# Router pipeline of a retention, mLSTM and product-key expert layer: scores in halves, an earlier spread of keys, projections two blocks ahead

## Chip, cores and metric

The kernel runs on one core of one Trainium2 chip. The metric is the device time of one execution in microseconds (us), the median of several runs. Lower is better.

## The reference, cut to what matters

The layer mixes 1,024 tokens of width 1,024, adds the result to its input, and then sends each token through a product-key expert layer. The part that the change touches is this:

```python
# mixing: one decay per head and chunk, and exp(-m) as a floor of the denominator
c_mem = decay[..., None, None] * c_mem + einsum('bhs,bhsk,bhsv->bhkv', w, k_c, v_c)
den = maximum(abs(einsum('bhlk,bhk->bhl', q_c, n_mem)), exp(-m_new)[..., None])
...
x = x + y @ w_out                              # output projection and residual add
xn = rms_norm(x, norm2_g)
# router: 8 heads, two halves of a query, 128 keys each
q = (xn @ wq).reshape(t, 8, 2, 128)
sub = einsum('thpd,hpnd->thpn', q, keys)
s_top, i_top = top_k(sub, 16)                  # 16 lists of 128 scores per token
cand = s_top[:, :, 0, :, None] + s_top[:, :, 1, None, :]
best, flat = top_k(cand, 16)
expert = i1 * 128 + i2                         # looked up in i_top by flat
gates = softmax(best)
```

## The kernel before

The kernel has four stages, one after the other with a barrier between them: mixing, router, a stage that builds gate tables (`pair_stage`), and the experts. All work is in float32, in 8 blocks of 128 tokens. Each stage gives every engine its own program, written by hand; semaphores order them. `name_done` and the like are counts, and `wait_ge(e["x1_done"], b)` waits until the count is at least b. An engine runs its program strictly in order.

**Mixing** (`mix_stage`). TensorE's `body(b)` makes the projections of block b from the loaded weights. Between them stand small products; among them L646 turns the input weights, and L648 spreads four values of each of the four heads (`cat`, two decays and two floors) over all 128 partitions, with one product per head against a table `select` that holds ones in one row. VectorE reads both (L415 to L418). ScalarE makes `cat` at L320 and L321. POOL does the two final sums of the rotation (`rotate`) and stores y.

**Router** (`router_stage`). For block b the steps are these.

- TensorE projects y by `w_out` into two PSUM banks (`project`, L887). `out_of(b)` gives banks 0 and 1, and banks 6 and 7 for block 1 alone.
- VectorE adds the result to x (`residual`, L953, which raises `x1_done` to b + 1). ScalarE sums the squares and VectorE scales into `xh` (`norm`, L965, `xh_done`).
- TensorE transposes `xh` into banks 0 and 1 (L896), ScalarE copies that into `x2T` (L830, L831).
- TensorE multiplies by `wq`, 16 tiles of queries, four to a bank in banks 2 to 5 (L903). ScalarE copies each bank (L839). TensorE multiplies the copies by the keys, 16 tiles of scores in the same banks (L912). ScalarE copies each bank into `sub` (L846), and each copy raises `sub_copied` by one, so four per block.
- VectorE's `body(b)` takes the top 16 of 16 lists, eight lists at a time (L972 to L982), then, for the blocks that need it, makes the low part of `xt` (L996), then does `residual(b + 2)`, the top 16 of the pair sums, `norm(b + 2)`, and decodes the chosen places. The decoding needs copies of the keys' indices in `tree`, which ScalarE writes (L854); VectorE waits for them at L1046. In blocks 3 to 7 ("dense") the picks go to `picked`, which TensorE transposes in bank 6 two blocks later (`pairs`, L920).

TensorE's turn for block b + 1 comes after the scores of block b. It transposes block b + 1, projects block b + 2, and then makes the queries and the scores of block b + 1. ScalarE's turn copies the transposes, does its part of `norm`, copies the queries, and only then does the exponential of block b (L852), the spread of keys (L854) and the copies of the scores. SP loads y and x and stores the sums; POOL stores `xh`.

Of the kernel before, what the change touches and what calls it, by code (L numbers as in the profile page):

```python
# [16 lines left out]
ALU = mybir.AluOpType  # L17
# [47 lines left out]
def mix_stage(nc, io, y_dram, weights, ident, out_banks, ahead):  # L65
# [14 lines left out]
    with ExitStack() as ctx:  # L80
# [8 lines left out]
        def sem(name):  # L89
# [41 lines left out]
        small = sb("small", [H, 24])  # L131
        cat = sb("cat", [H, 4])
        wtok = wv[:, :, :, P]
        bc = sb("bc", [P, H, 4])
# [24 lines left out]
        names = ("ss_done eps_done xs_done xT_ready hT_done gates_ready gsb_done mx_ready mx_copied conv_done "  # L159
                 "conv_exp cT_done gateT_ready gate_read gate_abs gate_log gate_diff gate_exp w_ready w_copied "  # L160
                 "rq_ready q_parts qr_done rk_ready k_parts kr_done rv_ready v_copied mv_ready v1_copied "
# [85 lines left out]
        @block.gpsimd  # L247
        def _(pool):
            nc.gpsimd.memset(mxb[:, :, :], 0.0).then_inc(zeroed, 1)
            nc.gpsimd.memset(S[:, :, :], 0.0).then_inc(zeroed, 1)  # L250
            nc.gpsimd.memset(C[:, :, :], 0.0).then_inc(zeroed, 1)
            nc.gpsimd.memset(m_seq[:, :], 0.0).then_inc(zeroed, 1)

            def rotate(b):

                for name, r in (("q", qr), ("k", kr)):
                    pool.wait_ge(e[name + "_parts"], b + 1)
                    nc.gpsimd.tensor_tensor(r[:, :, 0:64], rot[:, 0, :, :], rot[:, 1, :, :], ALU.subtract)
                    nc.gpsimd.tensor_tensor(r[:, :, 64:128], rot[:, 2, :, :], rot[:, 3, :, :], ALU.add).then_inc(
                        e[name + "r_done"], 1)  # L260

            def store(b):
                pool.wait_ge(e["ym_done"], b + 1)
                pool.dma_start(y_dram[bass.ds(b, 1), :, :].rearrange("a p n -> p (a n)"),
                               yT[:, :, :].rearrange("p h t -> p (h t)")).then_inc(y_stored, 16)

            rotate(0)
            with pool.Fori(1, NB) as b:
                rotate(b)
                store(b - 1)  # L270
            store(NB - 1)
            pool.wait_ge(y_stored, 16 * NB)
# [80 lines left out]
        def _(dve):  # L353
# [176 lines left out]

            dve.wait_ge(zeroed, 4)
            eps(0)
# [8 lines left out]
        def _(pe):  # L541
# [40 lines left out]
            def body(b, front=True, tail=True):  # L582
# [57 lines left out]
                if front:  # L640
                    by_token(b, P0, "mv", MV, "k_parts")
                    pe.wait_ge(loaded["tables"], 16 * TABLES)
                    if tail:
                        pe.wait_ge(e["hm_done"], b)
                    pe.wait_ge(e["gate_exp"], b + 1)
                    tp(sm_w, gates[:, 2, :], ident[0:H, 0:H])  # L646
                    for h in range(H):
                        last = mm(sm_bc[:, 4 * h:4 * h + 4], select[:, h, :], cat[:, :], start=True, stop=True)  # L648
                    last.then_inc(e["w_ready"], 1)
                    by_channel(b, P1, "rg", RG, "v_copied")  # L650
# [60 lines left out]
def router_stage(nc, io, weights, ident, y_dram, x1_dram, xn_dram, blocks, xt_hi, xt_lo, expert, gate, pair_t,  # L711
# [13 lines left out]
    with ExitStack() as ctx:  # L725
# [52 lines left out]
        @block.sync  # L778
        def _(sp):
            def fetch_y(b):  # L780
                sp.dma_start(yT[:, :, :],
                             y_dram[bass.ds(b, 1), :, :].rearrange("a p (h t) -> p (a h) t", t=P)).then_inc(ld["y"], 16)

            def turn(b, more=True):
                sp.wait_ge(e["x1_done"], b)
                if more:
                    fetch_y(b)
                sp.dma_start(x1_dram[bass.ts(b - 1, P), :], xin[:, :]).then_inc(ld["x1"], 16)

# [5 lines left out]
            for b in range(1, 3):  # L795
                turn(b, more=False)
            with sp.Fori(3, NB) as b:
                turn(b)
            sp.wait_ge(e["x1_done"], NB)
            sp.dma_start(x1_dram[T - P:, :], xin[:, :]).then_inc(ld["x1"], 16)  # L800
            sp.wait_ge(ld["x1"], 16 * NB)
# [10 lines left out]
        def _(act):  # L812
# [13 lines left out]

            def front(b, dense, more=True, pairs_of=None):

                act.wait_ge(e["xT_ready"], b + 1)
                nc.scalar.copy(x2T[:, 0:4, :], hv(banks[0]))  # L830
                nc.scalar.copy(x2T[:, 4:8, :], hv(banks[1])).then_inc(e["xT_copied"], 1)  # L831
# [5 lines left out]
                for i in range(4):  # L837
                    act.wait_ge(q_ready[i], b + 1)
                    nc.scalar.copy(qT[:, 4 * i:4 * i + 4, :], hv(banks[2 + i])).then_inc(q_copied[i], 1)  # L839
                    if i == 1 and pairs_of is not None:  # L840
                        pairs(pairs_of)

            def scores(b):
                for i in range(4):
                    act.wait_ge(s_ready[i], b + 1)
                    nc.scalar.copy(sub[:, i, :], banks[2 + i][:, :]).then_inc(e["sub_copied"], 1)  # L846

            def body(b, next_dense, more=True, last=False, pairs_of=None):
                if not last:
                    front(b + 1, next_dense, more, pairs_of)  # L850
                act.wait_ge(e["best_done"], b + 1)
# [4 lines left out]
                if not last:  # L856
                    scores(b + 1)

# [4 lines left out]
            front(0, False)  # L863
            scores(0)
            with act.Fori(0, gathered - 1) as b:
# [11 lines left out]
        def _(pe):  # L877
            mm, tp = nc.tensor.matmul, nc.tensor.transpose

            def project(b):  # L880

                by_block = x2T if isinstance(b, int) and b == 1 else yT
                if by_block is yT:
                    pe.wait_ge(ld["y"], 16 * b - 16)
                for n, bank in enumerate(out_of(b)):
                    for k in range(KC):
# [3 lines left out]

            def front(b, more=True, pairs_of=None):
# [9 lines left out]
                for j in range(J):  # L901
                    for k in range(KC):
                        last = mm(hv(banks[2 + j // 4])[:, j % 4, :], wq[:, k, j * P:(j + 1) * P], x2T[:, k, :],  # L903
                                  start=(k == 0), stop=(k == KC - 1))
                    if j % 4 == 3:
                        last.then_inc(q_ready[j // 4], 1)
                    if j == 7 and pairs_of is not None:
                        pairs(pairs_of)
                for j in range(J):
                    if j % 4 == 0:  # L910
                        pe.wait_ge(q_copied[j // 4], b + 1)
                    last = mm(hv(banks[2 + j // 4])[:, j % 4, :], qT[:, j, :], by_key(keysT, j), start=True, stop=True)  # L912
                    if j % 4 == 3:
                        last.then_inc(s_ready[j // 4], 1)

# [17 lines left out]
            pe.wait_ge(e["sub_copied"], 4 * gathered + 4)  # L933
            front(gathered + 1)
            with pe.Fori(gathered + 1, NB - 2) as b:
                pe.wait_ge(e["sub_copied"], 4 * b + 4)
                front(b + 1, pairs_of=b - 1)
            pe.wait_ge(e["sub_copied"], 4 * (NB - 2) + 4)
            front(NB - 1, more=False, pairs_of=NB - 3)
            pairs(NB - 2)  # L940
# [3 lines left out]
        def _(dve):  # L944
# [845 lines left out]
```

## Time and profile before

| | |
|---|---|
| time, median of 3 runs | 3207.62 us (3204.42 to 3210.51) |
| time of the profiled execution | 3207.2 us |
| its span, first to last instruction | 3205.5 us |
| mean granted clock of TensorE | 0.969 |
| TensorE busy | 2991.8 us, 93% |
| VectorE busy | 2639.0 us, 82% |
| mixing | 0 to some 572 us |
| router | some 576 to 1022 us |
| later stages | 1024 us to the end |

A share of busy time is a mean over stages with different limits, so the stages have to be read one by one. In the rows, PE is TensorE's matmuls, PEld its weight loads, DVE is VectorE, ACT ScalarE, POOL GpSimd. A float32 product shows as two records. PEclk is the granted clock as a share of 2.4 GHz.

### The profile page before, as it was taken

To read this page: it belongs to the slowest core of one execution; us is meant where nothing else is said; L and a number is where in the kernel's file an instruction comes from. 1 tells how busy PE (TensorE), PEld (TensorE's weight loads), DVE (VectorE), ACT (ScalarE), POOL (GpSimd) and SP (SyncE) were. 2 spreads that over 40 slices of the span, in tenths; PEclk is the share of its full clock that TensorE was granted. 3 is DMA by queue.
4 is the path that set the end of the run, shared out by engine and by line. 5 is a ranking of instruction groups with operands and counts; after the bars stand their busy time and mean duration, and the time that the engine had idled before them with its cause. 6 is when DMAs were issued, how large, how long until landed. Compare 5 with 4: busy or idle time off the path is not lost.

```text
span 3205.5 us, 49215 instructions
## 1 busy us (share of the span) xinstructions
PE 2991.8 (93%) x18047; PEld 2610.9 (81%) x18047; DVE 2639.0 (82%) x4941; ACT 902.7 (28%) x1364; POOL 988.5 (31%) x824
## 2 busy tenths in 40 slices
PE   8999999899992786799999999999999999999998
PEld 6766776687882785699999999999999999999997
DVE  3565565278789885699999999999999999999974
ACT  3223331222222774222222222222222222222222
POOL 0000000000000000455455555555555555555510
PEclk9999999999996888899999999999999999999999
DMA  6000015111100467898899889898989999898951
GB/s 228 20 20 25 23 49 177 53 47 33 53 14 1 117 197 236 311 328 315 314 328 322 318 327 339 315 327 312 330 316 328 333 322 325 310 329 317 323 187 67
DMA packets 282902, 692.07 MB, mean 216 GB/s; under 512 B 26664, under 2 KB 111916, under 8 KB 282800
## 3 DMA queue, kind: packets, MB, share of 16 engines
q0 software_dynamic: 112896, 411.09, 36.9%
q1 hardware_dynamic: 151488, 264.21, 22.9%
q10 hardware_dynamic: 18416, 15.73, 1.5%
q8 instruction: 25, 0.41, 0.1%
q14 instruction: 77, 0.63, 0.1%
HBM read 632.23 MB, written 58.72 MB: 216 GB/s over the span
## 4 chain that ended last, share of the span: by engine, by line
PE 60%; DVE 5%; DMA 2%; issue 1%; DVEq 0%; ACT 0%; SPq 0%; ACTq 0%
PE pj L1411 28%; PE ob L1430 27%; PE tr L1401 3%; PE gb L1197 2%; DVE second L1178 2%; DVE first L1174 1%; DMA gate_scratch<-whole 1%; DMA raw<-in_peer_down 1%; DVE xg L1582 0%; DVE fine L1156 0%; DVE xo L1611 0%; DVE coarse L1160 0%; DVE xo L1703 0%; DVE dt_lo L1587 0%; DVE s_lo L1602 0%
## 5 line engine op out<-in xcount | busy, mean ns | idle before, releaser
L1376 POOL DMA_INDIRECT ring<-in_peer_down,rows x384 | 474.5, 1236 | 843.5 <-issue 449.6
L1376 POOL DMA_INDIRECT ring<-in_peer_up,rows x384 | 480.4, 1251 | 348.0 <-DVE xg L1582 160.6
L1582 DVE SCALAR_TENSOR_TENSOR xg<-ring,weight,xg 128x1024 f32<-128x1024 f32 x384 | 493.4, 1285 | 20.9 <-DVE xg L1582 0.9
L1430 PE MATMUL ob<-up_hi,s_hi 128*128 128x512 f32 x1280 | 499.8, 390 | 0.8 <-DVE xo L1611 0.7
L1430 PE MATMUL ob<-up_lo,s_hi 128*128 128x512 f32 x1280 | 499.2, 390 | 0.0
L1430 PE MATMUL ob<-up_hi,s_lo 128*128 128x512 f32 x1280 | 498.1, 389 | 0.0
L1411 PE MATMUL pj<-xt_hi,dt_hi 128*128 128x320 f32 x2048 | 477.9, 314 | 0.0
L1411 PE MATMUL pj<-xt_lo,dt_hi 128*128 128x320 f32 x2048 | 466.8, 309 | 0.0
L1411 PE MATMUL pj<-xt_hi,dt_lo 128*128 128x320 f32 x2048 | 466.7, 309 | 0.0
L1575 DVE SCALAR_TENSOR_TENSOR ring<-ring,xng 128x1024 f32<-128x1024 f32 x384 | 454.5, 1219 | 0.0
L1611 DVE TENSOR_TENSOR xo<-ob,xo 128x1024 f32<-128x1024 f32 x320 | 389.1, 1219 | 31.4 <-PE ob L1430 30.9
L1411 PEld LDWEIGHTS pj<-xt_lo,dt_hi 128*128 128x128 f32 x2048 | 342.8, 188 | 0.0
L1411 PEld LDWEIGHTS pj<-xt_hi,dt_lo 128*128 128x128 f32 x2048 | 342.6, 188 | 0.0
L1411 PEld LDWEIGHTS pj<-xt_hi,dt_hi 128*128 128x128 f32 x2048 | 339.1, 188 | 0.2 <-issue 0.2
L1430 PEld LDWEIGHTS ob<-up_hi,s_hi 128*128 128x128 f32 x1280 | 240.3, 188 | 51.4 <-DVE xo L1611 6.8
L1430 PEld LDWEIGHTS ob<-up_lo,s_hi 128*128 128x128 f32 x1280 | 240.3, 188 | 50.1
L1430 PEld LDWEIGHTS ob<-up_hi,s_lo 128*128 128x128 f32 x1280 | 240.3, 188 | 44.5
L1462 ACT CAST dt_hi<-tr 128x1024 fp32r<-128x1024 f32 x129 | 131.2, 1017 | 485.6 <-PE tr L1401 465.6
L903 PEld LDWEIGHTS pb<-ahead_y,weights 128*128 128x128 f32 x2048 | 230.0, 192 | 5.7 <-issue 2.9
L903 PE MATMUL pb<-ahead_y,weights 128*128 128x128 f32 x2048 | 230.7, 275 | 2.3 <-ACT ahead_y L831 2.3
L550 PE MATMUL out<-weights,hT 128*128 128x512 f32 x512 | 225.4, 594 | 0.0
L1467 ACT ACTIVATE pr<-pj 128x640 f32<-128x640 f32 x128 | 90.5, 707 | 441.7 <-PE pj L1411 441.7
(264 smaller groups left out, 3878.2 us busy)
## 6 DMA issues: line engine op xcount, KB each, us to landing
raw<-in_peer_down SPq DMA_DIRECT2D x129, 512.0 KB, 9.3
upr<-in_peer_up SPq DMA_DIRECT2D x128, 512.0 KB, 7.6
gw<-gate_scratch SPq DMA_DIRECT2D x128, 320.0 KB, 5.9
gate_scratch<-whole SPq DMA_DIRECT2D x4, 8192.0 KB, 28.0
weights<-in_w_in SPq DMA_DIRECT2D x7, 2048.0 KB, 14.8
weights<-in_peer_wq SPq DMA_DIRECT2D x4, 2048.0 KB, 8.0
gate_scratch<-whole ACTq DMA_DIRECT2D x1, 8192.0 KB, 34.9
ring<-in_peer_down,rows POOLq DMA_INDIRECT x384, 7.1
```

Of the source, the lines that this page charges most:

```text
L550: last = mm(bk[:, :], hT[:, k, :], w_in[:, k, col:col + W], start=(k == 0), stop=(k == KC - 1))
L903: last = mm(hv(banks[2 + j // 4])[:, j % 4, :], wq[:, k, j * P:(j + 1) * P], x2T[:, k, :], start=(k == 0), stop=(k == KC - 1))
L1178: V.tensor_tensor(second[i][:, :, :], iota[:, :].unsqueeze(1).broadcast_to([P, BY_DVE, P]), pair_t[:, 1, at].unsqueeze(2).broadcast_to([P, ...
L1376: nc.gpsimd.indirect_dma_start(buf[:, :], None, table, bass.IndirectOffsetOnAxis(ap=index, axis=0)).then_inc(arrived, 16)
L1401: last = tp(TR[:, k, :], raw[j][:, k * P:(k + 1) * P], ident[:, :])
L1411: last = mm(PB[:, i, 0:TD // 2], a[j][:, k, :], x[:, k, i * TD // 2:(i + 1) * TD // 2], start=(k == 0 and n == 0), stop=(k == KC - 1 and n ...
L1430: last = mm(OB[(par + tb) % 2][:, d], a[turn][j][:, tok], u[turn][j][:, d], start=(n == 0), stop=(n == 5))
L1462: A.copy(dt_hi[j][:, :, :], TR[:, :, :]).then_inc(hi_done[j], 1)
L1467: A.activation(halves(pr[j]), PB[:, :, 0:TD // 2], ACT.Gelu).then_inc(gelu_d[j].sem, 1)
L1575: V.scalar_tensor_tensor(slot, slot, 1.0, xng[:, :], ALU.mult, ALU.mult, accum_out=act_in[:, k:k + 1]).then_inc(read.sem, 1)
L1582: V.scalar_tensor_tensor(xg[:, :], slot, weight[:, k:k + 1], xg[:, :], ALU.mult, ALU.add).then_inc(read.sem, 1)
L1611: V.tensor_tensor(xo[:, tb, :], OB[(par + tb) % 2][:, :], xo[:, tb, :], ALU.add).then_inc(adds.sem, 1)
```

## The change

It has these parts.

- Mixing: a new tile `spread` holds `cat` on the diagonal of the heads, made by POOL (`diagonal`); one product with a matrix of ones replaces the four of L648.
- Router, scores in halves: TensorE makes two banks of queries and their scores, with one tile of the next bank between them, then the rest. VectorE starts its first eight lists when two of the four banks are copied.
- The spread of the keys stands ahead of the query copies in ScalarE's turn.
- The projection in TensorE's turn for block b is that of block b + 2, where it was that of b + 1, and it waits for `x1_done`. SP's loads of y move with it.
- The transposes of blocks 1 to 7 go to banks 6 and 7.

```diff
+        spread = sb("spread", [H, H, 4])
+        ones = sb("ones", [H, P])
...
+            nc.gpsimd.memset(ones[:, :], 1.0).then_inc(zeroed, 1)
...
+            def diagonal(b):
+                pool.wait_ge(loaded["tables"], 16 * TABLES)
+                pool.wait_ge(e["gate_exp"], b + 1)
+                nc.gpsimd.tensor_tensor(spread[:, :, :], select[:, :, 0:4],
+                                        cat[:, :].unsqueeze(1).broadcast_to([H, H, 4]), ALU.mult).then_inc(
+                                            e["spread_done"], 1)
+
             rotate(0)
+            diagonal(0)
             with pool.Fori(1, NB) as b:
                 rotate(b)
+                diagonal(b)
                 store(b - 1)
...
-            dve.wait_ge(zeroed, 4)
+            dve.wait_ge(zeroed, 5)
...
                     tp(sm_w, gates[:, 2, :], ident[0:H, 0:H])
-                    for h in range(H):
-                        last = mm(sm_bc[:, 4 * h:4 * h + 4], select[:, h, :], cat[:, :], start=True, stop=True)
-                    last.then_inc(e["w_ready"], 1)
+                    pe.wait_ge(e["spread_done"], b + 1)
+                    mm(sm_bc, ones[:, :], spread[:, :, :].rearrange("p h c -> p (h c)"), start=True,
+                       stop=True).then_inc(e["w_ready"], 1)
...
+        turned = lambda b: banks[0:2] if isinstance(b, int) and b == 0 else banks[6:8]
...
-            def turn(b, more=True):
+            def turn(b, ahead_of=True):
                 sp.wait_ge(e["x1_done"], b)
-                if more:
-                    fetch_y(b)
                 sp.dma_start(x1_dram[bass.ts(b - 1, P), :], xin[:, :]).then_inc(ld["x1"], 16)
 
                 sp.wait_ge(ld["x1"], 16 * b)
                 sp.wait_ge(e["xh_done"], b)
                 sp.dma_start(xin[:, :], io["x"][bass.ts(b, P), :]).then_inc(ld["x"], 16)
+                if ahead_of:
+                    sp.wait_ge(e["out_ready"], b)
+                    fetch_y(b + 1)
...
+            def queries_and_scores(b, pairs_of=None):
+                for part in range(2):
+                    for i in (2 * part, 2 * part + 1):
+                        act.wait_ge(q_ready[i], b + 1)
+                        nc.scalar.copy(qT[:, 4 * i:4 * i + 4, :], hv(banks[2 + i])).then_inc(q_copied[i], 1)
+                    if part == 0 and pairs_of is not None:
                         pairs(pairs_of)
+                    for i in (2 * part, 2 * part + 1):
+                        act.wait_ge(s_ready[i], b + 1)
+                        nc.scalar.copy(sub[:, i, :], banks[2 + i][:, :]).then_inc(e["sub_copied"], 1)
 
             def body(b, next_dense, more=True, last=False, pairs_of=None):
                 if not last:
-                    front(b + 1, next_dense, more, pairs_of)
+                    front(b + 1, next_dense, more)
                 act.wait_ge(e["best_done"], b + 1)
                 nc.scalar.activation(soft[:, 1, :, :], soft[:, 0, :, :], ACT.Exp).then_inc(e["exp_done"], 1)
                 for s in range(2):
                     spread = nc.scalar.copy(by_pick(tree[:, s, :, :]), keys_of(s, 0))
                 spread.then_inc(e["spread"], 1)
                 if not last:
-                    scores(b + 1)
+                    queries_and_scores(b + 1, pairs_of)
...
                 if by_block is yT:
                     pe.wait_ge(ld["y"], 16 * b - 16)
+                    pe.wait_ge(e["x1_done"], b)
...
+            def front(b, more=True, pairs_of=None, pairs_before=0):
+
+                first = isinstance(b, int) and b == 0
                 pe.wait_ge(e["xh_done"], b + 1)
+                if not (isinstance(pairs_before, int) and pairs_before == 0):
+                    pe.wait_ge(e["pair_copied"], pairs_before + 1)
                 for k in range(KC):
-                    last = tp(hv(banks[k // 4])[:, k % 4, :], xh[:, k * P:(k + 1) * P], ident[:, :])
+                    last = tp(hv(turned(b)[k // 4])[:, k % 4, :], xh[:, k * P:(k + 1) * P], ident[:, :])
                 last.then_inc(e["xT_ready"], 1)
+                if first:
+                    pe.wait_ge(e["xT_copied"], 1)
+                if more:
+                    project(b + 2)
                 pe.wait_ge(e["xT_copied"], b + 1)
-                if more and not (isinstance(b, int) and b == 0):
-                    project(b + 1)
...
+                if not first:
+                    pe.wait_ge(e["sub_copied"], 4 * b)
...
+                queries(range(0, 8))
+                if pairs_of is not None:
+                    pairs(pairs_of)
+                scores(0)
+                queries((8,))
+                scores(1)
+                queries(range(9, 16))
+                scores(2)
+                scores(3)
...
-            with pe.Fori(0, gathered) as b:
-                pe.wait_ge(e["sub_copied"], 4 * b + 4)
+            with pe.Fori(0, gathered + 1) as b:
                 front(b + 1)
...
+            front(gathered + 2, pairs_of=gathered, pairs_before=0)
+            front(NB - 2, more=False, pairs_of=NB - 4, pairs_before=NB - 4 - gathered)
+            front(NB - 1, more=False, pairs_of=NB - 3, pairs_before=NB - 3 - gathered)
             pairs(NB - 2)
             pairs(NB - 1)
...
             def body(b, dense, next_dense, more=True, last=False):
                 step = Chain(dve, e["dve_step"])
-                dve.wait_ge(e["sub_copied"], 4 * b + 4)
+                dve.wait_ge(e["sub_copied"], 4 * b + 2)
                 V.tensor_copy(spare[:, 0:1], iota[:, 0:1])
                 for j0 in range(0, J, 8):
+                    if j0 > 0:
+                        dve.wait_ge(e["sub_copied"], 4 * b + 4)
+                        V.tensor_copy(spare[:, 0:1], iota[:, 0:1])
```

`queries(js)` makes the query tiles js as before, and `scores(i)` waits for `q_copied[i]` and makes the four score tiles of bank i.

## Rows read from the trace of the kernel before

**Rows 1.** Windows, one of mixing, one of the router: stretch, length, busy, PEclk, DMA, GB/s.
```profile
125.00:190.00 65.00, 63.30 (x375) 46.21 (x374) 39.33 (x96) 20.11 (x38) 3.60 (x5) 1.00 0.07 24
...
674.00:723.00 49.00, 46.53 (x324) 38.46 (x323) 41.88 (x232) 11.37 (x19) 0.53 (x1) 1.00 0.13 43
```

**Rows 2.** Timeline of TensorE in mixing: start, duration, line, shapes, count.
```profile
119.68 1.03 PE L648 MATMUL bank<-cat,select 4*128 4x4 f32 x8
120.64 7.41 PE L560 MATMUL out<-hT,weights 128*128 128x128 f32 x64
```

**Rows 3.** Timeline of ScalarE in the same block, and POOL's line L259.
```profile
113.83 0.19 ACT L321 ACTIVATE cat<-small 4x2 f32<-4x2 f32 x1
...
L259 POOL TENSOR_TENSOR kr<-rot x8: 770/771/773, 43.1 to 506.2; 128x256 f32<-128x256 f32 x8
```

**Rows 4.** Waits of the router stage, 575 to 1030 us: total, times, longest.
```profile
DVE digit_f L1046 <- ACT hit L854: 44.0, 6, 12.4
```

**Rows 5.** Timeline of TensorE in the router, turn 2 and the next projections.
```profile
682.04 13.99 PE L887 MATMUL out<-weights,ahead_yT 128*128 128x512 f32 x32 [1.25 <-ACT ahead_y L831]
695.87 28.75 PE L903 MATMUL pb<-ahead_y,weights 128*128 128x128 f32 x256
724.45 3.74 PE L912 MATMUL pb<-weights,pqT 128*128 128x128 f32 x32
729.41 1.09 PE L896 MATMUL out<-ident,xh 128*128 128x128 f32 x8 [1.22 <-ACT weights L846]
731.74 15.69 PE L887 MATMUL out<-weights,ahead_yT 128*128 128x512 f32 x32 [1.25 <-ACT ahead_y L831]
747.27 28.75 PE L903 MATMUL pb<-ahead_y,weights 128*128 128x128 f32 x256
```

**Rows 6.** Timeline of VectorE in the router, the marks of its bodies.
```profile
629.89 0.15 DVE L988 COPY hit<-ahead_iota 128x1 f32<-128x1 f32 x1 [27.74 <-ACT weights L846]
...
639.83 1.65 DVE L972 MAX8 top<-weights 128x8 f32<-128x128 f32 x8
...
649.89 1.29 DVE L953 TENSOR_TENSOR ahead_xin<-out,ahead_xin 128x512 f32<-128x512 f32 x2 [0.22 <-DVE top_i L982]
...
661.19 0.29 DVE L1019 CAST top_f<-top_i 128x256 f32<-128x256 uint32 x1
...
686.73 0.15 DVE L988 COPY hit<-ahead_iota 128x1 f32<-128x1 f32 x1 [0.49 <-issue]
...
706.74 1.29 DVE L953 TENSOR_TENSOR ahead_xin<-out,ahead_xin 128x512 f32<-128x512 f32 x2 [0.22 <-DVE top_i L982]
...
755.81 1.23 DVE L996 TENSOR_TENSOR xt_lo<-ahead_y,xt_hi 128x1024 fp32r<-128x1024 f32 x1
...
889.91 0.15 DVE L988 COPY hit<-ahead_iota 128x1 f32<-128x1 f32 x1 [0.35 <-issue]
...
933.31 0.29 DVE L1046 TENSOR_SCALAR digit_f<-top_i 128x256 uint32<-128x256 uint32 x1 [6.78 <-ACT hit L854]
...
941.05 0.15 DVE L988 COPY hit<-ahead_iota 128x1 f32<-128x1 f32 x1
...
982.08 0.14 DVE L988 COPY hit<-ahead_iota 128x1 f32<-128x1 f32 x1
...
1021.77 0.29 DVE L1065 TENSOR_TENSOR picked<-soft,sums 128x128 f32<-128x128 f32 x1
```

**Rows 7.** Timeline of ScalarE in the router: spread of block 1, scores of block 2.
```profile
725.35 1.98 ACT L854 COPY hit<-top_f 128x1024 f32<-128x1024 f32 x2
727.23 2.05 ACT L846 COPY weights<-pb 128x512 f32<-128x512 f32 x4
```

**Rows 8.** Windows at the router's two ends, columns as in rows 1.
```profile
970.00:974.00 4.00, 0.21 (x2) 0.02 (x1) 3.59 (x16) 3.21 (x6) 0.00 (x0) 1.00 0.00 0
974.00:982.00 8.00, 0.00 (x0) 0.00 (x0) 7.55 (x15) 0.93 (x2) 0.00 (x0) 0.53 0.00 0
576.00:582.00 6.00, 5.58 (x19) 4.48 (x20) 1.44 (x4) 3.64 (x7) 0.00 (x0) 0.51 0.50 178
```

More of the change, by code:

```diff
@@ L159, in mix_stage @@
         names = ("ss_done eps_done xs_done xT_ready hT_done gates_ready gsb_done mx_ready mx_copied conv_done "
-                 "conv_exp cT_done gateT_ready gate_read gate_abs gate_log gate_diff gate_exp w_ready w_copied "
+                 "conv_exp cT_done gateT_ready gate_read gate_abs gate_log gate_diff gate_exp spread_done w_ready w_copied "
                  "rq_ready q_parts qr_done rk_ready k_parts kr_done rv_ready v_copied mv_ready v1_copied "
@@ L792, in turn @@
                 sp.dma_start(xin[:, :], io["x"][bass.ts(b, P), :]).then_inc(ld["x"], 16)
+                if ahead_of:
+                    sp.wait_ge(e["out_ready"], b)
+                    fetch_y(b + 1)
             fetch_y(2)
-            for b in range(1, 3):
-                turn(b, more=False)
-            with sp.Fori(3, NB) as b:
+            turn(1, ahead_of=False)
+            with sp.Fori(2, NB - 1) as b:
                 turn(b)
+            turn(NB - 1, ahead_of=False)
             sp.wait_ge(e["x1_done"], NB)
@@ L825, in pairs, with front @@
                     e["pair_copied"], 1)
-            def front(b, dense, more=True, pairs_of=None):
+            def front(b, dense, more=True):
                 act.wait_ge(e["xT_ready"], b + 1)
-                nc.scalar.copy(x2T[:, 0:4, :], hv(banks[0]))
-                nc.scalar.copy(x2T[:, 4:8, :], hv(banks[1])).then_inc(e["xT_copied"], 1)
+                nc.scalar.copy(x2T[:, 0:4, :], hv(turned(b)[0]))
+                nc.scalar.copy(x2T[:, 4:8, :], hv(turned(b)[1])).then_inc(e["xT_copied"], 1)
                 if dense:
@@ L836, in front @@
                     norm(b + 1)
[L837 to L840, printed above, removed]
+            def queries_and_scores(b, pairs_of=None):
[4 more added lines that the diff above has]
+                    if part == 0 and pairs_of is not None:
                         pairs(pairs_of)
[L843 to L846, printed above, removed]
+                    for i in (2 * part, 2 * part + 1):
+                        act.wait_ge(s_ready[i], b + 1)
+                        nc.scalar.copy(sub[:, i, :], banks[2 + i][:, :]).then_inc(e["sub_copied"], 1)
             def body(b, next_dense, more=True, last=False, pairs_of=None):
                 if not last:
-                    front(b + 1, next_dense, more, pairs_of)
+                    front(b + 1, next_dense, more)
                 act.wait_ge(e["best_done"], b + 1)
@@ L863, in _ @@
             front(0, False)
-            scores(0)
+            queries_and_scores(0)
             with act.Fori(0, gathered - 1) as b:
@@ L889, in project @@
                 last.then_inc(e["out_ready"], 1)
-            def front(b, more=True, pairs_of=None):
+            def front(b, more=True, pairs_of=None, pairs_before=0):
+                first = isinstance(b, int) and b == 0
                 pe.wait_ge(e["xh_done"], b + 1)
+                if not (isinstance(pairs_before, int) and pairs_before == 0):
+                    pe.wait_ge(e["pair_copied"], pairs_before + 1)
                 for k in range(KC):
-                    last = tp(hv(banks[k // 4])[:, k % 4, :], xh[:, k * P:(k + 1) * P], ident[:, :])
+                    last = tp(hv(turned(b)[k // 4])[:, k % 4, :], xh[:, k * P:(k + 1) * P], ident[:, :])
@@ L897, in front @@
                 last.then_inc(e["xT_ready"], 1)
+                if first:
+                    pe.wait_ge(e["xT_copied"], 1)
+                if more:
+                    project(b + 2)
                 pe.wait_ge(e["xT_copied"], b + 1)
-                if more and not (isinstance(b, int) and b == 0):
-                    project(b + 1)
[L901 to L914, printed above, removed]
+                if not first:
+                    pe.wait_ge(e["sub_copied"], 4 * b)
+                def queries(js):
+                    for j in js:
+                        for k in range(KC):
+                            last = mm(hv(banks[2 + j // 4])[:, j % 4, :], wq[:, k, j * P:(j + 1) * P], x2T[:, k, :],
+                                      start=(k == 0), stop=(k == KC - 1))
+                        if j % 4 == 3:
+                            last.then_inc(q_ready[j // 4], 1)
@@ new lines, in scores @@
+                def scores(i):
+                    pe.wait_ge(q_copied[i], b + 1)
+                    for j in range(4 * i, 4 * i + 4):
+                        last = mm(hv(banks[2 + i])[:, j % 4, :], qT[:, j, :], by_key(keysT, j), start=True, stop=True)
+                    last.then_inc(s_ready[i], 1)
+                queries(range(0, 8))
[4 more added lines that the diff above has]
+                scores(1)
@@ L929, in _ @@
             front(0)
-            with pe.Fori(0, gathered) as b:
-                pe.wait_ge(e["sub_copied"], 4 * b + 4)
+            with pe.Fori(0, gathered + 1) as b:
                 front(b + 1)
[L933 to L939, printed above, removed]
+            front(gathered + 2, pairs_of=gathered, pairs_before=0)
+            front(NB - 2, more=False, pairs_of=NB - 4, pairs_before=NB - 4 - gathered)
+            front(NB - 1, more=False, pairs_of=NB - 3, pairs_before=NB - 3 - gathered)
             pairs(NB - 2)
```

## Prediction

> **What bounds the kernel now.** I read the page first: TensorE is the busiest engine, but its 93% is a mean over four stages. So the windows by stage come next. TensorE works 63.3 of 65.0 us in a stretch of mixing and 46.5 of 49.0 us in one router block, with VectorE at 39.3 and 41.9 us [rows 1]. So mixing belongs to TensorE alone, and the router is a close race of two engines. The diff touches nothing after the router, so what these two stages gain or lose moves the rest as a whole.
>
> The waits of the router stage come next. VectorE idles 44.0 us over six blocks at L1046, until ScalarE has spread the keys (L854) [rows 4]. ScalarE spreads only after the fourth copy of the queries: from 725.35 us, for a block whose VectorE work began at 686.73 [rows 6, 7].
>
> Then the timeline, TensorE for one turn and VectorE for the starts of its bodies. TensorE's turn for block 2: projection from 682.04, queries from 695.87, scores from 724.45, the next transposes at 729.41 [rows 5]. That gives 13.83 us for a projection, 28.58 for sixteen query tiles (1.79 each), 3.74 for sixteen scores (0.93 for four), and 49.70 us for the whole turn (682.04 to 731.74) with its small waits. VectorE's body 0 starts at 629.89; its second eight lists start at 639.83 (9.94 later), the residual add that reads the projection's banks starts at 649.89 and takes 1.29, so that it ends 11.35 us after the second half began. Bodies 0, 5, 6, 7 start at 629.89, 889.91, 941.05, 982.08, and the last instruction ends at 1022.06 [rows 6].
>
> **Mixing.** Removed per block: four small products at L648, 119.68 to 120.64, which is 0.96 us of TensorE. Added: one product with 16 columns in place of 4; no row shows it, and the nearest one, L648 itself, makes it a quarter of the four, 0.24 us. Saved 0.72 us x 8 blocks = 5.8 us, all on the bound engine. Bounds: 0 (one as dear as all four) to 8 x 0.96 = 7.7 us; I take 5.8. By the Trainium skill (TensorE: Matmul & The Clock Gate, "Back-to-back issue gap") products of up to 64 columns start some 25 ns apart; the rows show 120 ns, and by the page's figure two passes would cost 0.05 us and the saving would be 7.3 us (an estimate from that page).
>
> Also added: a POOL multiply of 4 x 16 x 4 elements and a hop over POOL. Its input is ready at 114.02 us and TensorE gets to it at 119.68 [rows 2, 3], 5.7 us later; POOL's larger multiply, 128 x 256, takes 0.77 us [rows 3], so the new one is hidden. It is queued behind the rotations, which its input also follows, and ahead of the store of y, which waits for VectorE work of later. Without that cover it would cost at most about 1 us a block, 8 us in all. The memset of ones and the fifth count that VectorE waits for lie in the opening, under the weight loads: nothing.
>
> **Router: what is gained.** The spread moves ahead of the query copies, so it starts when top_f is written (661.49, 21.7 us after the second half's start at 639.83 [rows 6]) and takes 2.3 us with the exponential ahead of it (1.98 without [rows 7]). VectorE has the digit steps of L1025 to L1038 to do meanwhile, so the 44.0 us of L1046 go. The scores in halves let VectorE start after eight lists. Transposes in their own banks take no time away by themselves. ScalarE's query copies now wait behind the spread; as the queries come later still (below), nothing is late by that in blocks 1 to 5.
>
> **Router: what is added.** TensorE's turn for block b now projects block b + 2 and first waits for x1_done to reach b + 2. That count is given by the residual add of block b + 1, which sits in VectorE's body b - 1, behind all sixteen lists of block b - 1. Their second half is the last thing that turn b - 1 makes on TensorE. So TensorE, in order, ends its scores, makes the transposes (1.1 us), and stands: all queries and scores of block b are queued behind the projection, and VectorE's body b behind them. In the trace of before the same add for block 3 begins at 706.74, in body 1, while TensorE was ready to project at 682.04 [rows 5, 6]; it then projected block 3 into banks that the add for block 2 had read long before (that add ended at 651.18). This is a ring with no slack, and its length is a sum of rows:
> - last scores to the start of the second half: 0.7, a copy of 0.6 (four take 2.05 [rows 7]) and a semaphore
> - second eight lists and the residual add: 11.35; 1.2 more for xt_lo [rows 6] where the next block is dense (bodies 2, 3, 4)
> - projection, with the semaphore ahead of it: 0.1 + 13.83
> - eight query tiles 14.3, four scores 0.93, one tile 1.79, four scores 0.93: 17.95
> - seven tiles and eight scores: 12.55 + 1.87 = 14.42
>
> The sum is 58.35 us a block, 59.55 with xt_lo, against 47.3 us for TensorE's own work with its transposes. TensorE stands for 11.05 or 12.25 us per turn, in turns 1 to 5 (turns 6 and 7 project nothing): 2 x 11.05 + 3 x 12.25 = 58.9 us.
>
> **The clock after the stall.** TensorE did its last scores at 970.2; the granted clock was 1.00 (2.4 GHz) up to 974, with TensorE idle, and 0.53 from 974 to 982, so down at 1.2 GHz [rows 8]. A stall of 11 us is as long as that idle time and should end at 1.2 GHz too. After the restart at 576.4 it stayed there to 582, a mean of 0.51 [rows 8]; half of 5.6 us is 2.8 lost. Before's projections that met a lowered clock took 15.53 (731.74 to 747.27) instead of 13.83: 1.7 lost [rows 5]. I take c = 2.3 for each of five restarts, 11.5 us; bounds 0 and 14. The Trainium skill (TensorE: Matmul & The Clock Gate, "Loop structure matters more than you think") has a copy out of PSUM leave the clock up, with the matmuls following immediately; here they don't follow. Should it hold through such waits, the last term would be 0, the rival below.
>
> **The chain of starts.** Body 0: projection 2 now comes ahead of the queries of block 0, plus 13.8, and the half plus the missing tail give 14.4 back: 629.3 (was 629.89). Bodies 1 to 5 with c = 2.3: 690.0, 750.6, 812.5, 874.3, 936.5 (0.35 for the pair transposes in the last). Body 5 has 44.4 us of its own work (51.14 between starts less the wait of 6.78 at 933.31 [rows 6]), plus 4.5 because its second half comes at 14.5 and not at 9.94: body 6 at 985.4. There ScalarE's copies wait for the spread, to 40.8 after body 5's start, and eight tiles' scores are in at 44.5, under 48.9. Body 7: 41.0 + 0.1, 1026.5. End: 40.0, 1066.5, against 1022.1: 44.4 us late. With the 5.8 us of mixing: 3207.2 (the profiled execution's own time; its span is 3205.5) + 38.6 = 3245.8. The median of the runs is 3207.6, which gives 3246.
>
> **Rivals.**
> - *The clock stays up* through the stalls: 3207.6 + 32.9 - 5.8 = 3235. Against it: the fall in an idle time of this length [rows 8].
> - *TensorE isn't held (faster).* If the residual add is done when TensorE arrives at its projection, the stall of 58.9 us and its restarts fall away: the router ends at 1066.5 - 58.9 - 11.5 = 996.1, 26 us early, and the time is 3207.6 - 26.0 - 5.8 = 3176. It decides from one number: stall plus restart per turn below (26.0 + 5.8) / 5 = 6.4 us makes it faster, and I have 13.4 to 14.6. For it: both of the waits that it attacks are real. Against it: the add has ten microseconds of list work (9.94) ahead of it that can't start before TensorE's last scores.
> - *More is late:* another engine joins the ring (the load of y, issued now only after the previous projection and 40 us early by my count, or a copy of ScalarE behind its norm), say 2 to 4 us in each of five turns: 3256 to 3266.
> - *The hop over POOL isn't hidden* and eats the mixing gain: 3252 to 3260.
>
> **Chances.** Forecast 0.80, with its own range 3240 to 3252 (c from 1.5 to 2.8, mixing from 3 to 7). Clock up 0.06, faster 0.05, more late 0.06, POOL 0.03. The range of 3230 to 3256 takes in the forecast, the clock case and part of the POOL case: some 0.88 before errors of my sum that no case names. A stall that is partly hidden, between the forecast and the faster case, could land within 0.2% of before (6 us, about what a measurement of this kernel can tell from no change): 0.02, taken from the forecast. Slower 0.93, faster 0.05.
>
> **What would show it.** L887 waiting for VectorE's L953, five times, 11 to 12 us each, TensorE's clock down at each restart and projections of 15.5 to 16.6 us; L1046 with hardly a wait; VectorE waiting some 12 us ahead of each body and 4 to 5 us between its halves; 16 records at L648's successor and mixing's blocks 65.8 us apart instead of 66.5. Wrong if the residual add comes earlier than after the lists, or if TensorE has its projections behind it when it meets the wait.

## The result

The changed kernel takes 3244.76 us (median of 4 runs, 3243.64 to 3247.57); in the same session the kernel before took 3208.68 us. The ratio is 1.0116, with a 95% interval of 1.0098 to 1.0133: slower, by 36.1 us. The forecast was 3246.0 us. The profiled execution took 3247.57 us with a span of 3245.7 us, 40.2 us more than the span of before.

### The profile page after: what moved, and what is told of

Read it like the earlier page. It is cut to its first block, busy times and chain, and to the rows that moved or that the text cites. A ratio compares the mean times of both kernels' runs of the same rounds, so it can differ in the third digit from the quotient of the medians.

```text
span 3245.7 us, 49154 instructions
## 1 busy us (share of the span) xinstructions
PE 2992.2 (92%) x17999; PEld 2610.7 (80%) x17999; DVE 2639.7 (81%) x4949; ACT 907.2 (28%) x1364; POOL 994.4 (31%) x833
## 4 chain that ended last, share of the span: by engine, by line
PE 59%; DVE 4%; DMA 2%; issue 1%; DVEq 0%; ACT 0%; SPq 0%; ACTq 0%
PE pj L1441 27%; PE ob L1460 27%; PE tr L1431 3%; PE gb L1227 2%; DVE second L1208 2%; DVE first L1204 1%; DMA gate_scratch<-whole 1%; DMA raw<-in_peer_down 1%; DVE fine L1186 0%; DVE coarse L1190 0%; DVE xg L1612 0%; DVE xo L1733 0%; DVE xo L1641 0%; DVEq L720 0%; DVEq L1195 0%
```

## The profile after

The waits of the router stage, 570 to 1075 us: engine, line and what it waited for, then total us, times, longest.

```profile
DVE hit L1015 <- ACT weights L861: 78.9, 6, 27.2
...
PE out L903 <- DVE ahead_xin L980: 60.1, 5, 12.5
DVE hit L1019 <- ACT weights L861: 31.2, 8, 4.5
```

The wait of 44.0 us for the spread [rows 4] is gone from the list. In its place TensorE waits 60.1 us, in five turns, at its projection (L903, L887 of before) for the residual add (L980, L953 of before). VectorE in turn waits ahead of its bodies (L1015) and between their halves (L1019) for copied scores.

The timeline of TensorE shows one turn, from the last scores of block 0 to the last of block 1: start, duration, line, shapes, count, and in brackets the idle time before it.

```profile
632.13 2.00 PE L935 MATMUL pb<-weights,pqT 128*128 128x128 f32 x16
633.96 1.04 PE L914 MATMUL pb<-ident,xh 128*128 128x128 f32 x8
646.35 16.41 PE L903 MATMUL out<-weights,ahead_yT 128*128 128x512 f32 x32 [11.35 <-DVE ahead_xin L980]
662.60 14.45 PE L927 MATMUL pb<-ahead_y,weights 128*128 128x128 f32 x128
...
692.97 2.00 PE L935 MATMUL pb<-weights,pqT 128*128 128x128 f32 x16
694.80 1.04 PE L914 MATMUL pb<-ident,xh 128*128 128x128 f32 x8
707.19 16.71 PE L903 MATMUL out<-weights,ahead_yT 128*128 128x512 f32 x32 [11.35 <-DVE ahead_xin L980]
```

Beside [rows 5]: TensorE ends its scores and transposes at 635.0 and stands until 646.35. From one projection to the next are 60.84 us, where before took 49.70. The projection itself lasts 16.25 us up to the first query (646.35 to 662.60), not 13.83. The windows of the same stretch say why (length, busy and count of the five engines, PEclk, DMA, GB/s):

```profile
640.00:643.00 3.00, 0.00 (x0) 0.00 (x0) 2.93 (x19) 0.00 (x0) 0.00 (x0) 0.50 0.00 0
646.00:650.00 4.00, 3.65 (x5) 1.61 (x6) 3.55 (x28) 3.71 (x5) 0.00 (x0) 0.50 0.33 131
650.00:654.00 4.00, 4.00 (x9) 1.71 (x8) 3.93 (x37) 0.41 (x2) 0.00 (x0) 0.84 0.00 0
654.00:660.00 6.00, 6.00 (x15) 2.66 (x14) 5.59 (x23) 2.19 (x3) 0.53 (x1) 1.00 0.46 128
```

The granted clock is 0.50 (1.2 GHz) late in the stall and in the first four microseconds after it, mixed in the next four, and 1.00 (2.4 GHz) from 654 on. By the Trainium skill (TensorE: Matmul & The Clock Gate, "Loop structure matters more than you think") a matmul that has waited long runs at the lower clock, while a copy out of PSUM between matmuls that follow immediately does no harm; the trace agrees with the first half, with the 0.50 after 11.35 us of waiting. The five restarted projections last 16.25, 16.55, 16.20, 15.94 and 15.81 us up to their first query tile; an unstalled one of the same kernel (587.92 to 601.76) lasts 13.84. That is 11.6 us of clock.

The timeline of VectorE, the first instruction of each body, which answers to [rows 6]:

```profile
620.44 0.15 DVE L1015 COPY hit<-ahead_iota 128x1 f32<-128x1 f32 x1 [27.18 <-ACT weights L861]
...
681.28 0.15 DVE L1015 COPY hit<-ahead_iota 128x1 f32<-128x1 f32 x1 [12.32 <-ACT weights L861]
...
927.82 0.15 DVE L1015 COPY hit<-ahead_iota 128x1 f32<-128x1 f32 x1 [1.47 <-ACT weights L861]
...
977.01 0.15 DVE L1015 COPY hit<-ahead_iota 128x1 f32<-128x1 f32 x1 [0.35 <-issue]
...
1020.07 0.15 DVE L1015 COPY hit<-ahead_iota 128x1 f32<-128x1 f32 x1
...
1062.52 0.29 DVE L1095 TENSOR_TENSOR picked<-soft,sums 128x128 f32<-128x128 f32 x1
```

Three more bodies (start 742.42, 804.22, 865.92) lie between. From start to start: 60.84, 61.14, 61.80, 61.70, 61.90, 49.19 and 43.06 us, and 42.74 from the last to the end.

In mixing, TensorE's timeline, which answers to [rows 2]:

```profile
119.53 0.37 PE L660 MATMUL bank<-spread,ones 4*128 4x16 f32 x2
119.83 0.38 PE L572 MATMUL out<-hT,weights 128*128 128x128 f32 x1
```

The eight records of before are two, and take 0.30 us to the next start instead of 0.96. Its own input on POOL is early by far, and stays hidden (ScalarE's L333 is done with `cat` just before it):

```profile
114.00 0.20 POOL L273 TENSOR_TENSOR spread<-select,cat 4x16 f32<-4x16 f32 x1 [6.68 <-ACT cat L333]
```

**Where the time went, by stage, in the profiled executions.** The first router projection starts at 571.21 us, before 579.86: 8.65 earlier. From there to the end of the router's last instruction (1062.81, before 1022.06) are 491.6 us instead of 442.2: 49.4 longer. Together +40.7; the spans differ by 40.2, so what follows the router moved as a whole.

## The experiments

Two theories stood to be told apart. *The ring*: projection b + 2 in turn b must wait for a residual add that lies behind VectorE's second eight lists, which wait for TensorE's last scores, so that TensorE stands, and restarts at the lower clock. The rival: the turns are long for another reason (halved scores, the spread ahead of the copies, loads), and TensorE's wait is only where it shows. Ratios are to the kernel before in the same session (3206.28 us, 15 runs, for the first four; 3207.18 us, 17 runs, for the rest).

**The mixing part alone**, in the kernel before:

```diff
-                    for h in range(H):
-                        last = mm(sm_bc[:, 4 * h:4 * h + 4], select[:, h, :], cat[:, :], start=True, stop=True)
-                    last.then_inc(e["w_ready"], 1)
+                    pe.wait_ge(e["spread_done"], b + 1)
+                    mm(sm_bc, ones[:, :], spread[:, :, :].rearrange("p h c -> p (h c)"), start=True,
+                       stop=True).then_inc(e["w_ready"], 1)
```

> The kernel before with the mixing part alone (one product for the decays, the diagonal made by POOL). Theory: the saving is the product time on TensorE, 0.66 us a block as the changed kernel's trace has it, so 4 to 5.5 us faster than before (3203 to 3205), and the further 3.9 us that the changed kernel gained between the last mixing block and the router come from the clock and may or may not be there. Rival: both belong to the mixing part, 8.7 us faster. Other rival: the hop over POOL is felt, no gain.

Measured: 3201.29 us, 0.9987 [0.9978, 0.9996]: 5.0 us faster. The trace holds more than one number, though. The router starts 9.9 us earlier (569.95 against 579.86), of which the products explain 8 x 0.66 = 5.3; then all six projections of the router take 15.5 us or more, the last 17.04, where before has two at 14.0 and four at 15.5 to 15.7, and the router is 3.4 us longer. Between these two profiled executions the spans differ by 6.1 us: 5.3 from the products, 4.6 gained beside them ahead of the router, 3.4 lost in it (6.5, of which 0.4 is lost again behind it). The last two are changes of the clock that partly cancel: in the last projection it was 0.50 from 878 to 882 us, and ahead of the router the small products of the tail run at full speed (shown below for the changed kernel). So the measured 5.0 us fits the products' gain, but is not that alone.

**The residual add between the halves**, in the changed kernel: the same ring, shorter by eight lists.

```diff
                     if j0 > 0:
+                        if more:
+                            residual(b + 2)
                         dve.wait_ge(e["sub_copied"], 4 * b + 4)
...
-                if more:
-                    residual(b + 2)
```

> The changed kernel with one move on VectorE: the residual add of block b + 2 stands between the two halves of the lists, where VectorE waits for scores anyway, instead of behind them. Theory (TensorE is held by that add): TensorE's waits of 60.1 us for it vanish with the 11.6 us of restarts at the lower clock, turns of 47.4 to 47.7 us, total about 3174 (3168 to 3182). Rival: another wait stands right behind (loads of y or x, the spread ahead of the query copies, the banks), and the total stays above 3200.

Measured: 3169.4 us, 0.9882 [0.9867, 0.9897], 75.4 us faster than the changed kernel, by moving one add. TensorE's timeline at the place where it stood for 11.35 us:

```profile
680.45 1.04 PE L914 MATMUL pb<-ident,xh 128*128 128x128 f32 x8
681.32 1.88 PE L903 MATMUL out<-weights,ahead_yT 128*128 128x512 f32 x4
```

The projection follows the transposes with no wait, and a turn takes 46.8 us. Nothing else of the change was touched, so the rival falls as far as this stall goes: halves and spread alone don't make the turns long. By the starts of VectorE's bodies, 72.4 of the 75.4 us were won in the five turns that had the stall. Most of the rest is body 5 (47.12 us and not 49.19), where the add now hides in VectorE's own wait for scores.

**The stall filled**, in the changed kernel: eleven products into a free bank while TensorE would stand. They compute nothing that is used.

```diff
+                if more and not first:
+                    pe.wait_ge(e["xT_copied"], b + 1)
+                    for _ in range(11):
+                        mm(banks[7][:, :], ident[:, :], w_out[:, 0, 0:512], start=True, stop=True)
                 if more:
                     project(b + 2)
```

> The changed kernel with 11 idle products of 512 columns (results not used) put into each of the five stalls of TensorE, into bank 7 after its copy. They take 9.6 us, less than the stall. Theory (the projection behind a stall runs at 1.2 GHz because TensorE stood): projections of 13.9 us in place of 15.8 to 16.6, starts of the bodies otherwise the same, total 11 to 12 us less than the changed kernel, 3233. Rival (the clock falls for another reason, or the stall is not what costs): no change, or slower by the added products.

Measured: 3234.91 us, 1.0091 [1.0078, 1.0105], 9.9 us faster than the changed kernel. TensorE's timeline:

```profile
634.49 9.71 PE L921 MATMUL pb<-weights,ident 128*128 128x512 f32 x22 [1.16 <-ACT ahead_y L845]
644.67 13.97 PE L903 MATMUL out<-weights,ahead_yT 128*128 128x512 f32 x32 [0.47 <-DVE ahead_xin L984]
```

The wait has the same end: the projection starts 12.4 us after the transposes in both kernels. But it takes 13.97 us instead of 16.41. The windows of this stretch (columns as above) show that the clock stayed up:

```profile
634.00:640.00 6.00, 5.51 (x13) 2.58 (x14) 5.93 (x42) 0.44 (x1) 0.00 (x0) 1.00 0.00 1
640.00:645.00 5.00, 4.53 (x11) 1.82 (x10) 4.74 (x26) 0.44 (x1) 0.00 (x0) 1.00 0.00 0
```

Useless work made the kernel faster; most of the clock's term (11.6 us by the trace) came back.

**The projection back in turn b**, in the changed kernel: project(b + 1) instead of project(b + 2), without the wait for `x1_done`, and the loads of y as before. Everything else of the change stays.

```diff
                 if by_block is yT:
                     pe.wait_ge(ld["y"], 16 * b - 16)
-                    pe.wait_ge(e["x1_done"], b)
...
-                if first:
-                    pe.wait_ge(e["xT_copied"], 1)
-                if more:
-                    project(b + 2)
+                if more and not first:
+                    project(b + 1)
```

> The changed kernel with the projection one block ahead again (block b + 1 in the turn for block b, no wait for the add, loads of y as before); halves, early spread, own banks and mixing stay. Theory: the two-block lead with its wait is the only part that costs; without it VectorE starts body 0 some 14 us earlier and the turns take 48 to 50 us, total 3165 to 3185. Rival: the halves or the early spread cost too, total above 3200.

Measured: 3161.61 us, 0.9864 [0.9849, 0.9879]: level with its variant below and ahead of all others, 44.7 us under the kernel before and 83.1 under the changed one. Turns take 47.3 us, the sum that the prediction had made of TensorE's own work. The distance to the version with the add moved comes from the start: VectorE's body 0 begins at 606.5 us and not at 620.1, as projection 2 no longer runs ahead of block 0's queries. Of these 13.6 us, 9.3 are left at the end of the router (977.96 against 987.23). The turn in TensorE's timeline:

```profile
667.32 1.04 PE L912 MATMUL pb<-ident,xh 128*128 128x128 f32 x8
668.19 2.31 PE L901 MATMUL out<-weights,ahead_yT 128*128 128x512 f32 x5
```

**The spread ahead of the query copies alone**, in the kernel before:

```diff
                 if more:
                     norm(b + 1)
+
+            def scores(b, pairs_of=None):
                 for i in range(4):
                     act.wait_ge(q_ready[i], b + 1)
...
-
-            def scores(b):
                 for i in range(4):
                     act.wait_ge(s_ready[i], b + 1)
...
                 if not last:
-                    scores(b + 1)
+                    scores(b + 1, pairs_of)
```

The query copies are now the first part of `scores()`, which is called after the spread, and no longer the last part of `front()`.

> The kernel before with one part alone: the spread of the keys ahead of the query copies on ScalarE. Theory: VectorE's waits for the spread (44.0 us over six blocks) vanish, but TensorE's turns of 49.7 to 51.7 us stand right behind, so that VectorE waits for scores instead; only the lag of VectorE behind TensorE at the end is won, about 6 us, total 3199 to 3201. Rival (a wait is worth its length): 30 to 44 us faster, 3162 to 3176.

Measured: 3194.14 us, 0.9963 [0.9953, 0.9973]: 13.0 us faster, twice what I had expected. The wait moves, and VectorE now stands ahead of its bodies for copied scores:

```profile
DVE hit L988 <- ACT weights L846: 59.2, 7, 27.7
```

The rest is on TensorE, beside [rows 5]:

```profile
678.68 1.09 PE L896 MATMUL out<-ident,xh 128*128 128x128 f32 x8 [0.76 <-ACT weights L846]
681.01 13.99 PE L887 MATMUL out<-weights,ahead_yT 128*128 128x512 f32 x32 [1.25 <-ACT ahead_y L831]
```

The wait ahead of the transposes is 0.76 us, not 1.22, as the score copies no longer queue behind the spread; over the turns that makes 2.8 us. And five of the six projections take 14.0 us, one 15.69, where four of before's six took 15.5 to 15.7: 4.9 us less. Against these stands the first half of the last queries, which met the lower clock here and takes 16.18 us, not 14.56:

```profile
929.27 16.18 PE L903 MATMUL pb<-ahead_y,weights 128*128 128x128 f32 x128 [1.16 <-ACT ahead_y L831]
```

So TensorE's turns are some 6.0 us shorter in all, and that is about the part of the 13.0 us that goes beyond the expected 6. This is read from the traces; no run separates the terms.

**The last two turns**, in the changed kernel: for blocks 6 and 7 the first two of the four query copies ahead of the spread.

```diff
                 if not last:
                     front(b + 1, next_dense, more)
+                if early:
+                    copy_queries(b + 1, 0)
                 act.wait_ge(e["best_done"], b + 1)
```

> The changed kernel with ScalarE's copies of the first two query banks of blocks 6 and 7 ahead of the spread again. Theory: in turns 6 and 7, which project nothing, TensorE waits 9.4 and 6.4 us for these copies and restarts at the lower clock, which makes the second half late for bodies 6 and 7 (43.1 and 42.7 us in place of 41.1 and 40.0): 4 to 5 us less than the changed kernel, 3240. Rival: the late second half comes from the halves themselves: no change, 3245.

Measured: 3240.38 us, 1.0104 [1.0089, 1.0119], 4.4 us less than the changed kernel. TensorE's waits for query copies are down from 9.39 and 6.40 us to 1.06 and 0.27, those for the add are as they were:

```profile
PE out L909 <- DVE ahead_xin L986: 60.1, 5, 12.5
```

**The same in the version with the projection back**, for block 7 alone (one call of the last turn has `early=True`).

> The variant with the projection one block ahead again, and ScalarE's copies of the first two query banks of block 7 ahead of the spread. Theory: the wait of 6.7 us of TensorE in turn 7 vanishes and the last body takes 40 us in place of 41.8: 1 to 2 us less than that variant, 3160. Rival: nothing, 3161.6.

Measured: 3161.54 us, 0.986 [0.9845, 0.9874], beside 3161.61: no difference. The 1 to 2 us expected are below what these runs can tell (3157.3 to 3163.8). In the traces the wait of 6.69 us is gone, and the last body takes 40.0 us where it took 41.7.

**Without halves**, on the version with the projection back: VectorE waits for all four banks of scores ahead of its body.

```diff
                 step = Chain(dve, e["dve_step"])
-                dve.wait_ge(e["sub_copied"], 4 * b + 2)
+                dve.wait_ge(e["sub_copied"], 4 * b + 4)
```

> The variant with the projection one block ahead again, but VectorE waits for all four banks of scores before its first list; TensorE's and ScalarE's orders stay. Theory: body 0 starts 14 us later, and in each turn the spread, now 14 us later against TensorE, holds the query copies, so that TensorE stalls 6 to 8 us ahead of its first scores and restarts at the lower clock: turns of 54 to 56 us, total 3215 to 3235, slower than before. Rival: TensorE bounds the turns at 47.3 us with or without halves, and only the 14 us at the start are lost, 3176.

Measured: 3234.57 us, 1.0085 [1.0072, 1.0098]: one later wait of VectorE costs 73.0 us, more than the whole gain. In its waits both engines now stand for ScalarE:

```profile
DVE hit L1011 <- ACT weights L860: 110.8, 8, 27.8
...
PE pb L931 <- ACT pqT L855: 57.3, 7, 16.3
```

It is a ring as well. VectorE's body starts late, so the keys are ready late; ScalarE's query copies of the next block are queued behind their spread; TensorE's scores of the first half wait for those copies (57.3 us in seven turns), and so the next body starts late. ScalarE's timeline in one turn, where TensorE's first scores follow at 710.46 us:

```profile
707.94 1.97 ACT L868 COPY hit<-top_f 128x1024 f32<-128x1024 f32 x2
709.82 1.07 ACT L855 COPY pqT<-pb 128x512 f32<-128x512 f32 x2
```

Turns take 55 to 57 us instead of 47.3. With before's order on TensorE, all queries first, the same early spread held nothing back and gave 13.0 us; with the halved order it holds back the copies that the first scores need, unless the body starts early too. So neither part has a price of its own. That the halved order is what makes the difference is read from the waits: no run has the halves without the early spread.

## Why the prediction came out

**Mixing: right in kind, mis-sized on two sides.** The step was 0.72 us a block. Measured: 0.96 - 0.30 = 0.66, 5.3 us in all. The product of 16 columns costs 0.15 us a pass, 0.30 for its two, where the estimate from before's 4-column rows gave 0.24. An estimate from the Trainium skill (TensorE: Matmul & The Clock Gate, "Back-to-back issue gap") would have two passes at 0.05 us and 7.3 us saved; the measured 0.30 us is above both, and the measurement decides. Blocks are 65.93 us apart (119.53 to 185.46; predicted 65.8, before 66.58). POOL's hop is hidden, as predicted. Missed: the router starts 8.65 us early, not 5.8. Up to the last block's small products 4.75 us are gained (532.53 against 537.28), and 3.9 more in the tail behind them, where before ran at the lower clock and after doesn't; the prediction had no term for it. First before, then after, TensorE's timeline:

```profile
548.24 1.95 PE L579 MATMUL bank<-C,qT 128*64 128x129 f32 x8 [1.31 <-DVE C L366]
550.12 2.09 PE L571 MATMUL bank<-wv,kT 128*128 128x129 f32 x8
```

```profile
543.49 1.07 PE L591 MATMUL bank<-C,qT 128*64 128x129 f32 x8 [1.31 <-DVE C L378]
544.49 1.16 PE L583 MATMUL bank<-wv,kT 128*128 128x129 f32 x8
```

The same instructions after the same gap of 1.31 us, at half the speed and at full. Before's window of 548 to 552 has a granted clock of 0.50, after's of 543 to 547 has 1.00. The mixing part alone has this gain too, the kernel with the spread alone hasn't.

**The waits: right.** L1046's wait is gone, VectorE waits 12.3 to 12.8 us ahead of bodies 1 to 4 (ahead of body 5 most of it falls on the pair copies just before), and 4.4 to 4.5 us between the halves of bodies 0 to 5, in the 4 to 5 predicted (1.83 and 2.73 in the last two).

**The ring: right.** Predicted stalls 2 x 11.05 + 3 x 12.25 = 58.9 us; measured 11.35, 11.35, 12.36, 12.52, 12.52, which is 60.1: each 0.1 to 0.3 us longer than its forecast. Five periods from body 0 to body 5: 307.2 us predicted, 307.4 measured. Two edits that each cut the ring, the add moved and the projection moved, took away 75.4 and 83.1 us; the prediction's two terms (58.9 + 11.5) are 70.4. Each edit wins something besides (the add hides in a wait, or body 0 starts 13.6 us earlier), so neither is a clean measure of the two terms. The five turns alone give one: 72.4 us by the add moved.

**The clock: right in size.** Predicted 11.5 us, 11.6 by the trace, and 9.9 given back by the filled stalls. The 2.3 us for one restart was a choice between rows of 1.7 and 2.8 that came from other places; measured were 2.0 to 2.7, so that the mean fits is in part luck. The rival in which the clock stays up falls. The rival in which TensorE isn't held had a time of 3176 us; the two versions where it really isn't held take 3169.4 and 3161.6, but the changed kernel isn't one of them. Nothing else joined the ring (a load of y or a norm appears in none of TensorE's waits), so the rival of more lateness falls too.

**The last two turns: wrong, +4.7 us.** This is the step "there ScalarE's copies wait for the spread ... eight tiles' scores are in at 44.5, under 48.9", and after it 41.1 and 40.0 us for bodies 6 and 7. They took 43.06 and 42.74. The first halves were in time, as the step says (body 6 begins with 0.35 us of issue, no wait for scores). What it left out is what follows on TensorE, whose timeline shows:

```profile
957.93 0.49 PE L952 MATMUL pb<-ident,picked 128*128 128x128 f32 x3
967.82 2.08 PE L935 MATMUL pb<-weights,pqT 128*128 128x128 f32 x8 [9.39 <-ACT pqT L856]
969.69 3.11 PE L927 MATMUL pb<-ahead_y,weights 128*128 128x128 f32 x16
```

TensorE stands 9.39 us for the query copies, queued on ScalarE behind the spread:

```profile
965.31 1.97 ACT L869 COPY hit<-top_f 128x1024 f32<-128x1024 f32 x2
967.19 1.06 ACT L856 COPY pqT<-pb 128x512 f32<-128x512 f32 x2
```

It then restarts at the lower clock (four score tiles, eight records, in 2.08 us and 1.06 in other turns; one query tile, sixteen records, in 3.11 and not 1.95), and the second half of the scores comes late. VectorE's timeline has the wait between the halves of bodies 6 and 7, where the prediction had none:

```profile
988.76 0.15 DVE L1019 COPY hit<-ahead_iota 128x1 f32<-128x1 f32 x1 [1.83 <-ACT weights L861]
...
1032.70 0.15 DVE L1019 COPY hit<-ahead_iota 128x1 f32<-128x1 f32 x1 [2.73 <-ACT weights L861]
```

Where the query copies were put ahead of the spread, the wait fell to 1.06 us, body 6 took 41.2 us and the kernel 4.4 us less.

**The sum.** Mixing and its tail gave 2.9 us more than predicted, the router took 5.0 more (body 0 -0.2, five turns +0.2, body 5 +0.3, bodies 6 and 7 +4.7). The two errors partly cancel: +38.6 predicted, +40.2 between the profiled spans, +36.1 between the medians. So a total 1.2 us from the forecast is better than its terms are.

## What to carry to other kernels

A wait put on an in-order engine is to be followed round: if what it waits for is, over other engines, behind this engine's own last work, it is a ring, and its period is a sum of rows that can be made beforehand. Work fetched further ahead isn't freer for it: TensorE stood 60 us for an add that one line moved out of the way, and the rest of the change, freed of that ring, was worth 45 us. And parts that share a queue (here spread, query copies and halved scores on ScalarE) are to be priced together: the early spread alone was worth 13 us, with halves 45 in all beside the other parts, and with the halved order but a late start of VectorE the kernel was 27 us slower than before.

## What the runs showed of the hardware

The clock was down behind much shorter waits than I had counted on. Before's projections stand behind a gap of 0.76 to 1.22 us, the transposes in 1.09 us and a gap of 1.16 to 1.25 us; they took 15.5 to 15.7 us in four turns and 14.0 in two (one of each in [rows 5]). The windows of one of the slow ones in the kernel before:

```profile
732.00:736.00 4.00, 4.00 (x6) 1.57 (x6) 3.40 (x12) 0.68 (x1) 0.00 (x0) 0.57 0.00 0
736.00:740.00 4.00, 4.00 (x11) 1.73 (x10) 3.96 (x27) 0.00 (x0) 0.00 (x0) 1.00 0.00 0
```

With the spread alone moved, the gaps were 0.68 to 0.76 and 1.16 to 1.25 us, and five of six projections took 14.0 us. With the mixing part alone, the gaps were those of before in every turn, and all six took 15.5 us or more, also the one behind 0.76 and 1.25 us. So an edit in one stage can move some 2 to 5 us in another through the clock alone, with the same gaps in sight; what decides it from case to case stays open here.
